# Sparse and local attention: transposes two units behind the logits instead of one, values three instead of two

### Which function is being tuned?

```python
# sparse: 4 blocks of 128 queries, 8 heads, head width 64; block i sees key blocks 0..i
logits = einsum('bqhd,bqkd->bqhk', qb, k_sel) * attn_scale
logits = where(ok, logits, -inf)
out = einsum('bqhk,bqkd->bqhd', softmax(logits), v_sel)

# window: 4 blocks of 128 queries, 16 heads; block i sees key blocks i-1, i, i+1
logits = einsum('bqkgd,bskd->bkgqs', q_blk, k_blk) * scale
logits = where(valid, logits - slopes * dist, NEG_BIG)
probs = softmax(concatenate([logits, sink_col], -1))[..., :-1]
out = einsum('bkgqs,bskd->bqkgd', probs, v_blk)
```

### What was edited?

For units of the sparse and the window kind, T and V move one unit later: in turn u PE issues S(u), T(u-2), V(u-3), and the loops get one turn more. To let S run that far ahead, S(u) waits for max(u-2) (`max_ready`) and no longer for exp(u-2); it may, since the exponential of these kinds reads `soft_b` and not the logits' PSUM bank. In return max(u) waits for exp(u-2), which reads the `soft_b` buffer that max(u) overwrites. DVE's normalise moves one turn later too. The hook of the sparse stage is bounded, so that it does the same 16 blocks. ACT's loop is written the other way round: copy(u-2), then exp(u). The latent kind keeps everything (`lag` gives 1).

```diff
--- before.py
+++ after.py
@@ -577,6 +577,10 @@
                 return av[:, c, kv * 64:kv * 64 + 64]
             return vlat[:, c, h * VD:(h + 1) * VD]
 
+        def lag(units):
+
+            return 1 if units[0]["kind"] == "latent" else 2
+
         def place(un):
 
             i, h = un["i"], un["h"]
@@ -959,7 +963,7 @@
                 def scores(u):
                     lhsT, rhs = logit_operands(units[u])
                     if u0 + u >= 2:
-                        pe.wait_ge(probs, u0 + u - 1)
+                        pe.wait_ge(probs if units[u]["kind"] == "latent" else max_ready, u0 + u - 1)
                     T.matmul(ps[:, 4 + u % 2, 0:rhs.shape[-1]], lhsT, rhs, start=True, stop=True).then_inc(logits, 1)
 
                 def turn_probs(u):
@@ -985,15 +989,16 @@
                                       value_rows(un, un["c0"] + c), start=(c == 0), stop=(c == un["nc"] - 1))
                     mm.then_inc(attended, 1)
 
-                for u in range(len(units) + 2):
+                late = lag(units)
+                for u in range(len(units) + late + 1):
                     if hook is not None:
                         hook(u)
                     if u < len(units):
                         scores(u)
-                    if 1 <= u <= len(units):
-                        turn_probs(u - 1)
-                    if u >= 2:
-                        values(u - 2)
+                    if late <= u < len(units) + late:
+                        turn_probs(u - late)
+                    if u > late:
+                        values(u - late - 1)
 
 
             pe.wait_ge(vec_loaded, 16)
@@ -1325,10 +1330,13 @@
                         act.wait_ge(attended, u0 + u - 1)
                     own.do(copy(pt[:, u % 2, 0:un["nc"] * P], ps[:, 6 + u % 2, 0:un["nc"] * P], scale=1.0), probsT)
 
-                for u in range(len(units) + 1):
+                late = lag(units)
+                for u in range(len(units) + late):
+                    if late == 2 and u >= 2:
+                        copy_probs(u - 2)
                     if u < len(units):
                         exps_of(u)
-                    if u >= 1:
+                    if late == 1 and u >= 1:
                         copy_probs(u - 1)
 
             act.wait_ge(x_loaded, 16)
@@ -1621,6 +1629,8 @@
                     soft_b, _, _, sm = soft_buffers(un["kind"])
                     w = un["nc"] * P
                     dve.wait_ge(logits, u0 + u + 1)
+                    if un["kind"] != "latent" and u >= 2:
+                        dve.wait_ge(probs, u0 + u - 1)
                     src = ps[:, 4 + u % 2, 0:w]
                     if un["kind"] == "sparse":
                         own.do(V.tensor_tensor_reduce(out=soft_b[:, u % 2, 0:w], in0=src, in1=mask[:, un["i"], 0:w],
@@ -1662,11 +1672,12 @@
                                                src.rearrange("p (i e d) -> p i e d", i=blocks, d=64),
                                                by.rearrange("p (i e) d -> p i e d", i=blocks), ALU.mult), o_ready)
 
-                for u in range(len(units) + 2):
+                late = lag(units)
+                for u in range(len(units) + late + 1):
                     if u < len(units):
                         maxima(u)
-                    if u >= 2:
-                        normalise(u - 2)
+                    if u > late:
+                        normalise(u - late - 1)
                     if hook is not None:
                         hook(u)
 
@@ -1797,7 +1808,7 @@
             def beside_units(u):
                 if 4 <= u < NT * HEADS and u % 2 == 0:
                     later_block(u // 2 - 2)
-                if u >= NT * HEADS:
+                if NT * HEADS <= u < NT * HEADS + 2:
                     later_block(u - NT * HEADS + BESIDE - 2)
 
             attention(units_sparse(), U_SPARSE, beside_units)
```

### What does the profiler show before the change?

The page is one execution under the profiler, slowest core; times in us unless marked ns, Lnnn a source line. Parts: engine busy times, 40 slices in busy tenths (PEclk is TensorE's granted clock), DMA queues, the critical chain, the costliest instruction groups (busy, mean ns, idle before and its releaser), DMA issues.

```text
span 2358.9 us, 36447 instructions
## 1 busy us (share of the span) xinstructions
PE 2222.3 (94%) x12904; PEld 1252.7 (53%) x12904; DVE 1512.1 (64%) x2703; ACT 907.3 (38%) x1582; POOL 1363.5 (58%) x872
## 2 busy tenths in 40 slices
PE   5998989999999999989999999989998989899897
PEld 2544634555556666545555555554576435477643
DVE  6597757999986776068899999931045345544523
ACT  2212312455556666533333333412263222355322
POOL 6884267678755554576887777627600758700072
PEclk9999999999999999999999999999999999999999
DMA  7333444589879999999999999823300223200021
GB/s 278 100 97 138 157 143 134 167 300 354 314 225 286 297 349 304 284 364 315 323 337 329 334 331 332 281 70 100 98 1 10 89 65 105 89 10 1 18 83 43
DMA packets 218053, 451.51 MB, mean 191 GB/s; under 512 B 83200, under 2 KB 132544, under 8 KB 217920
## 3 DMA queue, kind: packets, MB, share of 16 engines
q1 hardware_dynamic: 119696, 313.67, 38.9%
q0 software_dynamic: 27648, 100.68, 12.1%
q10 hardware_dynamic: 70576, 35.40, 6.1%
HBM read 390.86 MB, written 58.82 MB: 191 GB/s over the span
## 4 chain that ended last, share of the span: by engine, by line
PE 46%; DVE 2%; issue 2%; POOL 1%; ACT 1%; DMA 1%; SPq 0%; DVEq 0%; POOLq 0%; ACTq 0%
PE ps L826 34%; PE ps L963 4%; PE ps L984 4%; PE ps L972 2%; PE ps L907 1%; DMA arena<-gate_mem 1%; POOL parts L752 0%; DVE ps L1575 0%; POOL arena L784 0%; PE ps L1232 0%; DVE arena L1632 0%; PE ps L1235 0%; DVE arena L1608 0%; PE ps L955 0%; DVE ps L2070 0%
## 5 line engine op out<-in xcount | busy, mean ns | idle before, releaser
L826 PE MATMUL ps<-hT,parts 128*128 128x416 f16 (+1 forms) x4800 | 935.3, 356 | 28.8 <-POOL parts L752 9.5
L826 PEld LDWEIGHTS ps<-hT,parts 128*128 128x128 f16 x4800 | 467.4, 98 | 476.6 <-issue 26.1
L826 PE MATMUL ps<-arena 128*128 128x416 f16 x3072 | 546.7, 341 | 14.7 <-DVE arena L2020 14.1
L749 POOL TENSOR_SCALAR parts<-ring 128x1024 f16<-128x1024 f32 x141 | 161.0, 1142 | 598.8 <-PE ps L826 573.9
L826 PEld LDWEIGHTS ps<-arena 128*128 128x128 f16 x3072 | 300.6, 98 | 261.5 <-issue 21.2
L758 POOL TENSOR_TENSOR parts<-ring,parts 128x1024 f16<-128x1024 f32 x120 | 256.0, 2135 | 198.4 <-ACT ring L1424 198.0
L752 POOL TENSOR_TENSOR parts<-ring,parts 128x1024 f16<-128x1024 f32 x141 | 307.6, 2181 | 11.8
L784 POOL TENSOR_TENSOR arena<-ring,arena 128x1024 f16<-128x1024 f32 x128 | 291.0, 2283 | 25.3 <-ACT arena L1461 23.5
L2015 DVE TENSOR_TENSOR route<-arena 128x416 f32<-128x416 f32 x128 | 181.7, 1419 | 124.8 <-DMA arena<-gate_mem 119.3
L826 PE MATMUL ps<-arena,parts 128*128 128x512 f16 x876 | 198.5, 386 | 11.3 <-DVE arena L1795 4.6
L1476 ACT ACTIVATE arena<-route 128x416 f16<-128x416 f32 x128 | 70.3, 549 | 325.3 <-DVE route L2015 325.3
(11 more groups left out here) (208 smaller groups left out, 2597.6 us busy)
## 6 DMA issues: line engine op xcount, KB each, us to landing
ring<-w SPq DMA_DIRECT2D x133, 512.0 KB, 3.6
ring<-u SPq DMA_DIRECT2D x128, 512.0 KB, 6.3
ring<-v SPq DMA_DIRECT2D x128, 512.0 KB, 4.8
act_mem<-spare SPq DMA_DIRECT2D x128, 208.0 KB, 5.0
gate_mem<-arena ACTq DMA_DIRECT2D x4, 6656.0 KB, 50.7
arena<-act_mem SPq DMA_DIRECT2D x128, 208.0 KB, 4.3
arena<-gate_mem SPq DMA_DIRECT2D x128, 208.0 KB, 5.4
arena<-ada_w SPq DMA_DIRECT2D x48, 512.0 KB, 5.7
```

Of the source, the lines that this page charges most:

```text
L749: G.tensor_scalar(dst[:, 0, :], src, WS, 1.0, ALU.mult, ALU.mult).then_inc(scaled, 1)
L826: ins = [T.matmul(out_, a, b, start=start and j == 0, stop=stop and j == 2) for j, (a, b) in enumerate(((lhs[0], rhs[0]), (lhs[0], rhs[1]) ...
```

### How long did it take before?

| | us |
|---|---|
| median of 3 runs (lowest, highest) | 2364.1 (2361.03, 2364.43) |
| the profiled execution: its time / its span | 2360.65 / 2358.9 |
| sparse attention, 220.2 to 271.9 | 51.7 |
| window attention, 1702.2 to 1804.4 | 102.2 |
| latent attention, 2066 to 2221 (not changed) | 155 |
| PE busy in the span | 2222.3 (94%) |

### What happened to the run time?

New time over old: 0.9942, so faster.

The changed kernel takes 2351.6 us, the median of five runs (2348.99 to 2355.55), beside 2364.4 for the kernel before on the same chip: the ratio is 0.9942, with an interval of 0.9925 to 0.9959. That is 12.8 us less, or by the interval 10 to 18. The profiled execution took 2350.81, its span 2349.0.

The account below looks back on a forecast made before the run. PE was taken as the bound, with waits of T hidden in its busy time. Gains of 10.4 (window stage), 3.3 (sparse stage) and 0.7 (moved block) sum to 14.4 us, from 2362.6 to 2348.2 us; range 2343 to 2357.

Parts of the forecast that it names:

- The reading of starts instead of busy time: Window stage: starts give the price of T's waits; two-chunk units take 1.10 us undisturbed, 1.61 waiting, 1.34 mean.
- rival of the busy count: Both stages: only PE's visible idle time returns, plus 0.7 for block 15; 5.0 us gained, 2357.6; chance 12%.
- that of an overlooked ring: Window stage: an unseen ring of waits keeps the pitch at 1.34, only block 15's move counts; about 2361.9; chance 7%.
- the chain: Two-chunk window units: S, max, exp, then T take 2.05 us; old order leaves 1.59, new order 2.69.
- Window stage: Whole window stage: PE at undisturbed paces ends at 1793.9 instead of 1804.4, 10.4 us gained.
- run-out: End of the window stage: PE waits for the last unit's S, max, exp and T; 0.4 us taken as lost.
- 1.6 us of low clock: Behind the window stage's first T: clock of 0.59 over 4.0 us, loss of 1.6 kept, its return left to the range.
- The rival of a clock held low in the steady part: Window stage: new pattern holds PE at the lower clock, two-chunk units cost 2.2 instead of 1.10; 2383.4; chance 4%.
- Sparse stage: Whole sparse stage: ends at 268.6 instead of 271.9, 3.3 us gained, bounds 1.5 and 6.5.
- This stays, so nothing is gained before it: Sparse stage: modulation block 0 still starts at 224.69, when its transfer lands; no gain before that.
- blocks that wait for their transfers: Sparse stage: sign that would show the forecast wrong, against block 6 near 237 and DVE without long waits.
- The moved block: End of the sparse stage: block 15 fills DVE's 2.20 us wait for the last V; 0.7 us gained.

Follow-up runs that it names:

- before_long: Kernel before with one more 128-column ScalarE copy ahead of each window-stage exponential; 2372.1 us, ratio 1.0026, window stage 108.4 us.
- after_long: Changed kernel with one more 128-column ScalarE copy ahead of each window-stage exponential; 2350.9 us, ratio 0.9944, window stage 92.6 us.
- exp_first: Changed kernel with ScalarE's loop the other way: exponential of u first, then copy of u-2; 2366.2 us, ratio 1.0006.
- after_early: Changed kernel with the sparse stage's first seven modulation blocks loaded as soon as their buffers are free; 2349.4 us, ratio 0.9918, sparse stage 47.2 us.
- window_only: Kernel before with the new order and waits in the window attention alone; 2351.2 us, ratio 0.9925.
- waits_only: Kernel before with the new waits of S and max, but T and V left in the old order; 2366.1 us, ratio 0.9999.

### Why was the prediction right, point by point?

**The number**: 2348.2 was forecast, with a range of 2343 to 2357, and 2351.6 was measured, 3.4 higher. Of these, 1.8 is the point from which the forecast counted (2362.6, where the median of before became 2364.4), and 1.6 is the gain, 12.8 instead of 14.4.

**The reading of starts instead of busy time**: right. It was the step on which all hung, and 9 us came out of PE's "busy" time. The rival of the busy count (5.0 us) and that of an overlooked ring (0.7) fall with the pace of 1.10 in every unit; `before_long` and `after_long` show the chain directly. The chain was read from one of the longer units: in most waiting two-chunk units of before, T comes 1.87 behind its S, not 2.05 (S at 1720.38, its T at 1722.25). That is still more than the 1.59 that the old order leaves and less than the 2.69 of the new one, so nothing hangs on it.

**Window stage**: 11.6 us instead of 10.4. The pace, the 3.38 us from the first S to T(0) and the work left behind it came out as summed: from T(0) to the end 87.16 us, where 86.3 of work and 0.4 of run-out were forecast, so the run-out was 0.5 larger than taken. The mis-sized term is the 1.6 us of low clock, which I kept, and which didn't return. PE at the start of the stage:

```profile
1703.59 1.13 PE L967 MATMUL ps<-arena 128*128 128x256 f32 x4 [0.69 <-ACT arena L1508]
1705.01 0.70 PE L967 MATMUL ps<-arena 128*128 128x256 f32 x2 [0.29 <-DVE arena L1642]
1706.97 0.44 PE L976 MATMUL ps<-ident,arena 128*128 128x128 f32 x2 [1.26 <-ACT arena L1319]
```

```profile
1707.00:1711.00 4.00, 4.00 (x28) 3.60 (x29) 1.97 (x8) 3.57 (x13) 0.00 (x0) 1.00 0.02 4
```

The third S splits the idle time into 0.29 and 1.26, where the earlier trace rows had 2.25, and the four us behind it run at 1.00 where the earlier trace rows had 0.59. The prediction had named this return and put it into its range. The rival of a clock held low in the steady part has nothing for it: 1.00 in both stretches.

The Trainium skill's "TensorE: Matmul & The Clock Gate", section "A second HAM failure mode: psum-queue depth-cycling", which the prediction weighed, tells of another kernel, in bf16, whose small idle times between groups make the clock swing. Here units that wait every turn or every second one ran at 1.00 in the old order, in `before_long` and, for the window stage as a whole, in `exp_first`; no run shows the swing in the steady part of these two stages.

**Sparse stage**: 1.6 us instead of 3.3, inside its bounds of 1.5 and 6.5. From S(16) on the sum was exact, 32.6 forecast, and 32.59 measured (238.96 to 271.55). The step that failed lies before: S(16) was to come 15.8 us behind the first S and came after 17.27. "This stays, so nothing is gained before it" was true of block 0 and left out what its wait does to PE, 1.72 us of idle time and a low clock behind it. Block 6, forecast 11.9 behind block 0 and near 237, came 14.19 behind it, at 240.34, later than the 239.72 of before. Without the idle time and the low clock, in `after_early`, it came 12.99 behind (223.18 to 236.17), with this wait of DVE just ahead of it:

```profile
235.69 0.56 DVE L1638 CUSTOM_DVE_ANT_0 arena<-ps,arena 128x384 f32<-128x384 f32 x1 [0.43 <-PE ps L969]
```

There S(16) comes 11.61 us behind block 0, in after 12.81, forecast were 11.3. So 1.2 of the 1.5 us go with the idle time and the low clock, and 0.3 with the assumption that DVE never waits between blocks 0 and 6: with both engines near their limit, DVE waited for an S three times, the longest 0.43 as shown, and block 6 came 1.1 later than summed. A further 0.2 is the edge of the stage, counted to 271.9 where the last V of before ends at 271.72. (PE's work in the upper bound is 8 x 5.50 = 44.0 and not 43.9; the bound is 6.4.) The prediction's sign for it, blocks that wait for their transfers, was on the list of what would make it wrong.

**The moved block**: 0.6 instead of 0.7. DVE at the end of the sparse stage, beside the earlier trace rows:

```profile
268.62 1.28 DVE L1693 CUSTOM_DVE_ANT_0 arena<-arena,route,vecs 128x1024 f32<-128x1024 f32 x1
...
271.69 0.69 DVE L1668 TENSOR_TENSOR arena<-ps,arena 128x512 f32<-128x512 f32 x1 [1.67 <-PE ps L988]
...
273.20 0.69 DVE L1616 TENSOR_SCALAR arena<-ps 128x512 f16<-128x512 f32 x1 [0.62 <-PE ps L959]
```

Block 15 stands ahead of the last normalise, and the first cut comes 1.51 behind it (1.4 forecast, 2.13 before), ended by PE's transposes.

**ACT's loop, "nothing"**: right, and `exp_first` shows what the other order would have cost: all of the gain. **The new wait**, max for exp(u-2), ended three waits of DVE in the window stage, 3.0 us together, none on the path in the steady part.

**The sum**: 11.6 + 1.6 + 0.6 = 13.9 us (of unrounded terms) in the stages, for 14.4 forecast. Two terms missed by 1.2 and 1.7 in opposite directions, so that the sum came within 0.5 of the stages' gain is luck in part. In the window stage the miss is three to four us of low clock that didn't come, in the sparse stage mostly the wait for block 0 and the low clock that did.

### What carries over to other kernels?

Where one engine hands work round a chain and back, price the wait by the starts of its records, and move the returning step back until the pitch times the lag covers the chain; the engines in between must keep their order, or, as in `exp_first`, the wait only moves to the next step. Then ask what the faster order reaches too early: here a transfer that had been hidden, and behind the idle time that it left the clock fell too. The slack that is left is read from the next engine's load per unit, 0.88 of 1.10 us here, 1.07 with the extra copy.

### What did the runs show of the hardware?

How long PE stood idle at the start of a stage went with the granted clock behind it. Ahead of the window stage's first work that needs an exponential PE stood idle 1.26 us in six profiles, and the clock behind it was 1.00 in all six; in the seven with 1.58 (one), 2.25 (five) and 2.57 us (one) it fell to half behind it, for 3.4 us in five of them and for 6.8 and 6.9 us in two. That cost some 1.5 us, and 1 more where it lasted longer. `after_long` differs from after there by the extra copy alone, which makes 1.58 of 1.26. In the sparse stage, by the longest idle time of the 14 us behind its first S, it fell in all six profiles with an idle time of 1.63 to 1.98 us, in none of the three in which the longest was 0.7 or less, and in two of the four with about 1.0 us (in `window_only` and `waits_only`, not in before and `before_long`). So near 1 us the same wait can be followed by either, and one profile doesn't tell which.

With ACT busy for 11.80 of 12.1 us, in `after_long`, PE's pace of 1.10 a unit was the same to the hundredth as with ACT busy for 12.95 of 16.00 in after.
